# The first weight tile ahead of the last modulation pair, and half of its products too

## The edit

The stream brings `hf.0` ahead of `ada6` and `ada7`. TensorE does the transposes after ms 2 as before, then the products of `hf.0` with chunks 0 to 3 (features 0 to 511), then mod 3 and ms 3, then the products with chunks 4 to 7. The coefficients are made in two halves, each after its own ms; ScalarE evacuates and VectorE splits in the same two halves. ScalarE rounds `hf.0` after the first half of its evacuations, and issues its own loads (constants, rows, `pT`) behind that; VectorE makes the low part of `hf.0` after the first two splits.

```diff
@@ stream_names
-    names = [f"ada{i}" for i in range(8)]
-    names += halves("hf", "hq", "cu") + STEP_TILES[0:3]
+    names = [f"ada{i}" for i in range(6)] + ["hf.0", "ada6", "ada7", "hf.1"]
+    names += halves("hq", "cu") + STEP_TILES[0:3]
@@ tensor
+            def half_product(name, j, pairs):
+                if (name, j) not in opened_halves:
+                    opened_halves[name, j] = begin(name, j), tile(f"{name}.{j}")
+                b, (wh, wl, first) = opened_halves[name, j]
...
+                for k in [2 * p + i for p in pairs for i in range(2)]:
+                    x_ready(k)
+                    for o in range(2):
+                        last = product3(...)
+                if pairs[-1] == 3:
+                    last.then_inc(psum_full, 1)
...
             for what, u in FIRST_MODULATION:
-                if (what, u) == ("mod", 3):
-                    pe.wait_ge(ident_loaded, 16)
-                    to_feature_form("mix", 1)
                 if what == "mod":
                     modulation(u)
                 else:
                     modulation_sum(u)
-            gemm_feature("hf", True)
+                if (what, u) == ("ms", 2):
+                    pe.wait_ge(ident_loaded, 16)
+                    to_feature_form("mix", 1)
+                    half_product("hf", 0, (0, 1))
+            half_product("hf", 0, (2, 3))
+            feature_half("hf.1", key=("hf", 1))
@@ scalar
+            act.wait_ge(norm_coef_ready, 1)
+            evacuate("mix", norm_a, mod[:, 0:8], (0, 1))
+            ahead("hf.0", 0)
             act.wait_ge(weights_loaded[TILE_NO["ada7"] % RAW], 16 * (TILE_NO["ada7"] // RAW + 1))
             act.dma_start(const[:, P:N_CONST], const_in[:, P:N_CONST]).then_inc(const_loaded, 16)
...
-            ahead("hf.0", 0)
-            act.wait_ge(norm_coef_ready, 1)
-            evacuate("mix", norm_a, mod[:, 0:8])
+            act.wait_ge(norm_coef_ready, 2)
+            evacuate("mix", norm_a, mod[:, 0:8], (2, 3))
@@ vector
-            wait_done("ms", 3)
-            V.scalar_tensor_tensor(out=norm_a, in0=mod[:, 8:16], ...).then_inc(norm_coef_ready, 1)
-            own(norm_coef_ready)
-            lo_ahead("hf.0", 0)
-            split_transposed("mix")
+                if what == "ms" and u >= 2:
+                    wait_done("ms", u)
+                    c = 4 * (u - 2)
+                    V.scalar_tensor_tensor(out=norm_a[:, c:c + 4], in0=mod[:, 8 + c:12 + c], ...)\
+                        .then_inc(norm_coef_ready, 1)
+                    own(norm_coef_ready)
+                    if u == 2:
+                        split_transposed("mix", (0, 1))
+                        lo_ahead("hf.0", 0)
+            split_transposed("mix", (2, 3))
```

More of the change, by code:

```diff
@@ L212, in psum_plan @@
     for what, u in FIRST_MODULATION:
-        if (what, u) == ("mod", 3):
+        plan.append((what, u))
+        if (what, u) == ("ms", 2):
             transposes("mix")
-        plan.append((what, u))
     def gemm(name):
@@ L574, in begin @@
             def begin(*key):
-                if key[0] not in ROW_STAGES:
+                if key != ("hf", 0) and key[0] not in ROW_STAGES:
+                    if PLAN[at[0]] == ("hf", 0):
+                        at[0] += 1
                     while PLAN[at[0]][0] in ROW_STAGES:
@@ L642, in feature_half @@
                 last.then_inc(psum_full, 1)
+            opened_halves = {}
+            def half_product(name, j, pairs):
+                if (name, j) not in opened_halves:
+                    opened_halves[name, j] = begin(name, j), tile(f"{name}.{j}")
+                b, (wh, wl, first) = opened_halves[name, j]
+                vh, vl = (w.rearrange("p (k n) -> p k n", k=DC) for w in (wh, wl))
+                for k in [2 * p + i for p in pairs for i in range(2)]:
+                    x_ready(k)
+                    for o in range(2):
+                        last = product3(b[:, o * T:(o + 1) * T],
+                                        (vh[:, k, o * P:(o + 1) * P], vl[:, k, o * P:(o + 1) * P]), x_part(k),
+                                        k == 0 and o == 0, k == DC - 1 and o == 1, first)
+                if pairs[-1] == 3:
+                    last.then_inc(psum_full, 1)
             def token_half(name, n, at_=0, key=None, kn=None, by_chunk=False):
@@ L1160, in square_root, with evacuate @@
                 A(root[:, 0:width], stat[:, 0:width], ACT.Sqrt).then_inc(root_ready, 1)
-            def evacuate(stage, scale, shift):
-                for j in range(4):
+            def evacuate(stage, scale, shift, pairs=range(4)):
+                for j in pairs:
                     b = wait_full("tr", stage, j)
@@ L1656, in split_input, with split_transposed @@
                 own(input_split)
-            def split_transposed(stage):
-                for j in range(4):
+            def split_transposed(stage, pairs=range(4)):
+                for j in pairs:
                     wait_done("tr", stage, j)
@@ L1785, in _ @@
                     modulation_columns(u)
-            wait_done("ms", 3)
-            V.scalar_tensor_tensor(out=norm_a, in0=mod[:, 8:16], scalar=1.0, in1=col("mix_w", 0, 8),
-                                   op0=ALU.add, op1=ALU.mult).then_inc(norm_coef_ready, 1)
-            own(norm_coef_ready)
-            lo_ahead("hf.0", 0)
-            split_transposed("mix")
+                if what == "ms" and u >= 2:
+                    wait_done("ms", u)
+                    c = 4 * (u - 2)
+                    V.scalar_tensor_tensor(out=norm_a[:, c:c + 4], in0=mod[:, 8 + c:12 + c], scalar=1.0,
+                                           in1=col("mix_w", c, 4), op0=ALU.add, op1=ALU.mult)\
+                        .then_inc(norm_coef_ready, 1)
[4 more added lines that the diff above has]
+            split_transposed("mix", (2, 3))
             for j in range(2):
```

## The program it belongs to

```python
c_act = jax.nn.silu(c)
mod = c_act @ ada_w[l] + ada_b[l]
sh1, sc1, g1, sh2, sc2, g2 = [m[:, None, :] for m in jnp.split(mod, N_MOD, axis=-1)]

h = rmsnorm(x, norm_mix_w[l]) * (1.0 + sc1) + sh1
proj = h @ w_in[l]
(hq, hf, hi, hg, sq, sk, sv, iq, ik, iw, cu) = jnp.split(proj, offsets, axis=-1)
```

## Baseline

| what | before |
|---|---|
| runs, median (lowest to highest) | 1238.32 us (1237.19 to 1238.75) |
| the profiled execution, its time and its span | 1238.07 us, 1236.3 us |
| mean granted TensorE clock, of full | 0.959 |
| busy: PE, DVE, ACT | 1116.1 (90%), 761.7 (62%), 535.2 us (43%) |
| chain that ended last: PE, DVE, ACT, DMA | 72%, 16%, 6%, 3% |
| weight tiles: issues, KB each, median from issue to landing | 179, 1024, 4.9 us |
| from 30 to 46 us: PE busy, granted clock, DMA share | 11.02 of 16 us, 0.79, 0.96 |
| from 46 to 60 us: PE busy, granted clock, DMA share | 11.82 of 14 us, 1.00, 0.42 |

### Profiler output for the unedited kernel

The page is one execution under the profiler, slowest core; times in us unless marked ns, Lnnn a source line. Parts: engine busy times, 40 slices in busy tenths (PEclk is TensorE's granted clock), DMA queues, the critical chain, the costliest instruction groups (busy, mean ns, idle before and its releaser), DMA issues.

```text
span 1236.3 us, 18462 instructions
## 1 busy us (share of the span) xinstructions
PE 1116.1 (90%) x7844; PEld 1013.9 (82%) x7844; DVE 761.7 (62%) x966; ACT 535.2 (43%) x723; POOL 0.2 (0%) x4
## 2 busy tenths in 40 slices
PE   6779889969999989956979999998899979999997
PEld 4779777759998878954779999888799779999887
DVE  2664556857775456267486666458475786656467
ACT  4562327354433334475543333334454543333333
POOL 0000000000000000000000000000000000000000
PEclk9888999989999998987999999999899999999999
DMA  9632664215555535410224554542533334554541
GB/s 388 262 115 105 273 241 168 103 68 173 190 183 193 186 137 221 162 69 3 100 103 171 186 189 173 202 170 104 222 137 137 110 130 171 188 187 174 202 170 35
DMA packets 33697, 200.93 MB, mean 163 GB/s; under 512 B 3152, under 2 KB 4688, under 8 KB 11984
## 3 DMA queue, kind: packets, MB, share of 16 engines
q1 hardware_dynamic: 32048, 190.30, 42.5%
q10 hardware_dynamic: 1568, 9.46, 2.0%
HBM read 198.70 MB, written 1.05 MB: 162 GB/s over the span
## 4 chain that ended last, share of the span: by engine, by line
PE 72%; DVE 16%; ACT 6%; DMA 3%; issue 2%; SPq 0%; DVEq 0%; ACTq 0%
PE bank L598 21%; PE bank L604 21%; PE bank L603 21%; DVE w_lo L1637 5%; DMA raw<-wstream 3%; DVE hT_lo L1655 2%; PE bank L867 1%; PE bank L781 1%; ACT w_hi L1187 1%; PE bank L691 1%; DVE hT_hi L1654 1%; PE bank L723 1%; PE bank L674 1%; DVE x_res L2102 1%; PE bank L774 1%
## 5 line engine op out<-in xcount | busy, mean ns | idle before, releaser
L1637 DVE TENSOR_TENSOR w_lo<-raw,w_hi 128x2048 fp32r<-128x2048 f32 (+1 forms) x159 | 358.3, 2257 | 159.9 <-ACT w_hi L1187 153.8
L1187 ACT ACTIVATE w_hi<-raw 128x2048 fp32r<-128x2048 f32 (+1 forms) x159 | 299.5, 1886 | 268.3 <-PE bank L598 238.0
L598 PE MATMUL bank<-hT_hi,w_hi 128*128 128x256 f32 (+1 forms) x1360 | 391.1, 288 | 21.2 <-DVE w_lo L1637 14.0
L603 PE MATMUL bank<-hT_lo,w_hi 128*128 128x256 f32 (+1 forms) x1360 | 388.6, 286 | 0.0
L604 PE MATMUL bank<-hT_hi,w_lo 128*128 128x256 f32 (+1 forms) x1360 | 388.5, 286 | 0.0
L598 PEld LDWEIGHTS bank<-hT_hi,w_hi 128*128 128x128 f32 (+1 forms) x1360 | 262.9, 193 | 24.9 <-DVE w_lo L1637 15.5
L603 PEld LDWEIGHTS bank<-hT_lo,w_hi 128*128 128x128 f32 (+1 forms) x1360 | 262.9, 193 | 0.5
L604 PEld LDWEIGHTS bank<-hT_hi,w_lo 128*128 128x128 f32 (+1 forms) x1360 | 262.7, 193 | 0.6
L598 PE MATMUL bank<-w_hi,hT_hi 128*128 128x256 f32 (+3 forms) x448 | 145.0, 324 | 31.6 <-DVE w_lo L1637 17.0
L604 PE MATMUL bank<-w_hi,hT_lo 128*128 128x256 f32 (+3 forms) x448 | 141.6, 316 | 0.0
L603 PE MATMUL bank<-w_lo,hT_hi 128*128 128x256 f32 (+3 forms) x448 | 141.5, 316 | 0.0
(11 more groups left out here) (284 smaller groups left out, 1040.4 us busy)
## 6 DMA issues: line engine op xcount, KB each, us to landing
raw<-wstream SPq DMA_DIRECT2D x179, 1024.0 KB, 4.9
arena<-prow ACTq DMA_DIRECT2D x2, 2560.0 KB, 11.0
x_res<-x ACTq DMA_DIRECT2D x1, 1024.0 KB, 14.5
rows<-prow ACTq DMA_DIRECT2D x2, 512.0 KB, 13.3
out<-x_res SPq DMA_DIRECT2D x4, 256.0 KB, 2.2
const_sb<-const ACTq DMA_DIRECT2D x1, 872.0 KB, 8.5
raw<-wstream SPq DMA_DIRECT2D x1, 768.0 KB, 4.0
raw<-wstream SPq DMA_DIRECT2D x1, 544.0 KB, 3.7
```

The source lines that it names most:

```text
L598: ins = mm(o, a[0], b[0], start=start, stop=False)
L603: mm(o, a[0], b[1], start=False, stop=False)
L1187: A(w_hi[n % HI][:, 0:m], raw[:, slot % RAW, 0:m], ACT.Copy).then_inc(weights_rounded, 1)
L1637: V.tensor_tensor(w_lo[slot][:, 0:m], raw[:, slot, 0:m], w_hi[n % HI][:, 0:m].bitcast(F32), ALU.subtract).then_inc(weights_split, 1)
```

## Forecast, written ahead of the run

TensorE was taken to be bound by a serial chain, not its own work; hf.1's sigmoids start 5 to 7 us later with no slack behind, so 1238.3 + 6 = 1244.3 us, range 1240.3 to 1248.5.

## Measured

The edit cost 0.52% of the run time.

| what | before | after |
|---|---|---|
| runs, median (lowest to highest) | 1237.76 us (1236.65 to 1238.75) | 1244.8 us (1243.85 to 1245.9) |
| after to before, 95% interval | | 1.0052 (1.0033 to 1.0071) |
| the profiled execution, its span | 1236.3 us | 1242.0 us |
| PE busy | 1116.1 us | 1115.0 us |

The change makes the kernel slower by 0.52%, about 6.4 us. The work is the same; the first lines of the page after show a longer span and no more work in it.

A forecast was written before the change was run, and what follows sets the result against it.

The forecast's parts named there:

- The mechanism: Around the change: low part leaves the coefficients' chain, but the last modulation pair goes behind half of the products; 6 us slower.
- hf.0's low part end at 34.6: First tile: rounding of 1.9 us reaches 32.2, low part 34.6; TensorE, done with transposes at 30.6, idles 4 us.
- The sum itself: Evacuations before the first products: transposes' first half full near 28.9, four evacuations at 0.47 us reach 30.3.
- 24 of the 48 matmuls end near 39: First half products, first at the lower clock; pair ends 41.4, coefficients 43.9, two evacuations (0.95) and split (1.2) give 46.1.
- the other 24 end at 49 to 50.5: Second half of the first tile's products, behind the second input split at 46.1.
- hf.1's products start at 50.1: ScalarE evacuates until 45.8, rounds the next tile until 47.7, low part ends at 50; start was 46.3 before.
- hq.1's load issued at 50.1: Load waits for hf.1's start, takes 4.9 us or more, lands 55 to 57, rounded by 57 to 59, ahead of hf.1's sigmoids.
- the chain behind has no slack: After hf.1's sigmoids, which start 5 to 7 us later: the delay passes on whole, so 6 us are added.
- Its strongest way to be not slower: Low part ready at transposes' end: half products fill idle time, second half starts near 45, late load returns most: 1237.5 us.

## Review

### Why the prediction was right

The main cause is shown: putting the last modulation pair behind half of the first products delays the second half of the coefficients by more than the earlier start wins. The products began 5.0 us earlier (34.04 instead of 39.07), but the pair began 7.8 us later (38.38 instead of 30.62). With the pair alone put back ahead of the products, the ratio to the kernel before fell from 1.0052 to 0.9994, some 7 us; with the stream alone put back it stayed at 1.0046. The run with the pair put back kept the late load of hq.1, the late low part of hf.0, the lower clock of hq.1's products and the later loads of ScalarE, so none of these is the main cause.

The costs do not add up one by one. With the low part of hf.0 made early, the pair left where it was, the kernel took 1240.4 us: more than half of the loss was gone, because what holds up the half products holds up the pair behind them as well.

The prediction said 1244.3 us, 6 us more than before; 1244.8 was measured, 6.4 us more by the ratio. The mechanism held. That the number is so close is in part luck, as the steps show:

- It had hf.0's low part end at 34.6, with TensorE idle for 4 us. The low part ended at 33.9, and the products started at 34.04. The idle time was 6.6 us, because the sums and transposes ahead ran at the full clock and were over at 27.4 instead of 30.6; its end is set by ScalarE and VectorE, so the longer idle time cost nothing. The sum itself has a slip: four evacuations of 0.47 us from 28.9 on reach 30.8, and not 30.3. With the stream's old order put back, where the transposes took as long as before, the rounding began at 30.58 and the products at 35.00; the faster transposes hid the slip.
- It had 24 of the 48 matmuls end near 39, the pair at 41.4, the second input split at 46.1. Measured 38.4, 40.3 and 45.0: 0.6 to 1.1 us early.
- It had the other 24 end at 49 to 50.5, that is 2.9 to 4.4 us after that split. They took 5.5 us, from 45.08 to 50.6: all but the first ran 0.21 us apart, the lower of the two levels (granted clock 0.54 from 47 to 51 us), after a wait of 2.9 us. The term was at least 1.1 us too small, and the start, 1 us early, made up for it.
- It had hf.1's products start at 50.1, when their low part is made. They started at 50.4, but behind hf.0's; the low part was ready at 48.9.
- It had hq.1's load issued at 50.1 and hf.1's sigmoids 5 to 7 us late. The load was issued at 50.8 and landed at 55.7, and the sigmoids came 5.5 us late: 4.3 us are hf.0's later end, 1.1 us the wait for the rounding. In the kernel before, the new stream alone cost 0.20% (0.06 to 0.33%), so this is real. What it adds within the change is not shown: with the old stream put back the median was the same.
- It added 6 us because the chain behind has no slack. This is the least exact step. The shift did reach hq.1's products whole (5.5 us), but these took 8.4 us to their sigmoid instead of 6.1, about half of them at the lower clock, so it grew to 7.8 us. Near 260 us the roundings of the weight tiles came only 5.8 us later than before, as did the last ones of the program. The clock gave part of it back: one tile's products from 180.7 us on took 7.5 us before (granted 0.73 from 180 to 184 us), and 6.1 us in the change, where the record reads 1.00. The prediction foresaw neither, and the two nearly cancelled.
- Its strongest way to be not slower, 1237.5 us, was a low part that is ready when the transposes end. With the low part made early, as far as the engines' order allows, the half products started 3.1 us sooner, after 3.5 us idle for the input split instead. The products of hf.1 began near 47.5, not 45, and the kernel was still 0.21% slower than before.

What the change held that was worth having: the coefficients in halves, with neither the new stream nor the new order of TensorE, took 1236.3 us, 0.18% faster (0.08 to 0.28%).

### What to carry to other kernels

When idle time of an engine is filled with work from further on, look at what stood behind that idle time: here the filler itself was preceded by 6.6 us of waiting for its operands, and a pair of tiles that was ready near 30 us, and from which a chain through three engines hangs, waited behind it. The head of the longest chain goes first, the filler into the wait that it leaves. And when a load moves forward in a ring of buffers, ask which later load inherits its buffer and what that one now waits for.

### What the runs showed of the hardware that was not expected

The same 16 sums and 16 transposes took 3.6 + 3.65 us in the three profiles with the old stream order (the kernel before, the change with the old stream, the coefficients in halves alone), and 2.0 + 1.95 us in the four with the new one. That is about the ratio of the two levels as the first half products show it in TensorE's timeline after: 0.21 us apart until 37 us, 0.12 us from there. The stream's order is not shown to be the reason. The profiles differ from the first pair on: its 32 matmuls, from 6.6 us, took 3.92 to 3.95 us in the three and 3.53 to 3.71 us in the four, and they were over before the seventh load of the stream was issued, the first whose tile is another. The next tile's 16, at 12.4 us, took 1.93 to 1.94 us against 1.07 to 1.42. Why the profiles fall into these two sets is open; with seven it may be chance.

The granted clock's record doesn't show it. Two windows of the kernel before, with the columns of the windows above:

```profile
20.00:24.00 4.00, 4.00 (x35) 1.80 (x36) 2.37 (x8) 3.39 (x13) 0.00 (x0) 1.00 1.03 426
24.00:27.00 3.00, 3.00 (x15) 3.00 (x16) 0.66 (x2) 3.00 (x12) 0.00 (x0) 1.00 0.99 410
```

The same windows of the change:

```profile
20.00:24.00 4.00, 4.00 (x38) 1.94 (x37) 2.38 (x8) 3.27 (x12) 0.00 (x0) 0.58 1.01 422
24.00:27.00 3.00, 3.00 (x28) 3.00 (x28) 0.97 (x4) 3.00 (x12) 0.00 (x0) 1.00 0.99 407
```

From 24 to 27 us both say 1.00, yet 28 matmuls were done in one and 15 in the other. The Trainium skill, "TensorE: Matmul & The Clock Gate", section "Seeing it yourself", warns that the trace's events of the clock gate have been seen to be unreliable on trn2; the two rows from 24 to 27 us agree, and the time of a matmul is the surer sign. It is the kernel before whose record fails: it reads 1.00 from the start to 35 us, though 16 matmuls of a modulation tile took 1.93 us at 16.4 us in both kernels, and the record of the change reads 0.50 there (15 to 20 us).

The level after a wait was not set by the wait's length alone either: hq.1's products started after 2.40 us idle in the kernel before and ran at the full clock, and after 2.40 and 2.41 us in the change with the old stream and in the coefficients in halves alone, where the first third of them ran 0.21 us apart and the sigmoid came 7.5 us after their start instead of 6.1.
